# Four positions of a cached page to a partition, and all value pages issued by the sync engine

## The chip, the cores and the metric

The kernel runs on one core of a Trainium2 chip. The metric is the device time of one execution in microseconds (us); 0.001 us is 1 ns. The core has a matrix engine (TensorE, PE in the rows, with its weight loads as PEld), a vector engine (VectorE, DVE), a scalar engine (ScalarE, ACT), GpSimd (POOL) and a sync engine (SP) that issues transfers. Sixteen DMA engines do the transfers. Each engine runs its own instructions in order and waits on semaphores for the others.

## The reference, cut to what matters

One step of a two-layer decoder runs for a prompt of 256 tokens and for 8 sample sequences of 4 new tokens each, which already have 2048 positions in a paged cache. Layer 0 has a gated convolution beside block-sparse attention (MoBA), layer 1 a state-space mixer, and each is followed by a gated FFN. The change touches the attention of the samples only:

```python
cand = cache_k[page_table[:, :n_cand * ppb]]          # 16 pages of 128 positions: 8 blocks of 256
k_mean = jnp.mean(cand..., axis=(2, 4))               # one mean key for a block and head
gate = jnp.einsum('bhqd,bnhd->bhqn', qh, k_mean)
_, sel = lax.top_k(gate, 3)                           # each query attends to 3 of the 8 blocks
s_sel = jnp.einsum('bhqd,bhqkd->bhqk', qh, k_sel) * scale
p = jax.nn.softmax(jnp.concatenate([s_own, s_sel], axis=-1), axis=-1)
out = p[own] @ v_own + p[sel] @ v_sel
```

There are 8 heads of 64 features. A page holds 8 heads x 128 positions x 64 features in float32, 256 KB. The own block has the 4 new tokens alone, since 2048 is a multiple of 256.

## The kernel before, in words

**Pages in SBUF.** All 16 pages of a sequence are loaded, K and V. A slot of the buffer `kv` holds one block, which is two pages: page `half` of the block lies on the partitions `half`, `half + 2`, and so on, and each partition has two neighbouring positions (`j`) of each head, so that a transfer (`load_block`, issued in `load_sequence`, line 479) is made of runs of 2 x 64 float32, 512 bytes. `KVS` = 8 slots hold a sequence. A second buffer `kv2` of the same size lies over the weight ring, which is idle in this stage. The K pages of all sequences go through `kv`. The V pages of sequences 0, 2, 4, 6 and 7 go to `kv`, those of 1, 3 and 5 to `kv2`.

**K stage.** `k_phase` on TensorE takes two blocks a step. It transposes the pages (line 788) into the banks `trb[0]` and `trb[1]`, which ScalarE (line 1271) and VectorE (line 1607) copy to SBUF, and multiplies the queries with them (line 809); the scores of step p - 1 are put between the transposes of step p. Four steps make a sequence. Then VectorE's `move_scores` copies a sequence's scores to `S` (128 partitions of query rows, 4 x 128 columns; two of four row groups belong to one block of a pair, two to the other) and forms each block's sum and maximum (lines 1589 and 1590). SP loads the next sequence's slot as soon as the semaphore `tr_full` says that its two turns are done.

**Gate.** A product with the 0/1 matrix `same` (`same_rows`, line 831) adds rows that belong to one query. `same` has two halves, one for the first and one for the second block of a pair, so gate and denominators each take two matmuls. VectorE chooses the blocks (`choose`) and makes a bias for each row and block pair. ScalarE's `sample_exp(b)` takes the exponential of a sequence's scores, 4 instructions of 128 columns, each with its own bias column and its own row sum (line 1305). ScalarE does this for all 8 sequences in a row, with one copy (`copy_sample(0)`, line 1314) after the fourth, before its part of the prompt's attention begins. The first denominators cover sequences 0 and 1 (`PARTS`), the second the other six. The own tokens' probabilities come after the second, and the last matmul of sequence 0's values (line 933) needs them.

**Values.** For each sequence TensorE turns the probabilities (line 867, after VectorE's diagonal, line 1704), does a step of the prompt's attention, multiplies with V (`values`, line 924, 16 matmuls, four row groups at a time) and turns the output of the sequence before (line 942). VectorE does parts of the convolution in between.

**Who issues V.** SP issues six of the eight slots of a sequence in `load_sequence`; the slots in `ACT_SLOTS`, 3 and 7, are issued by ScalarE. It does so at three places: between its copies in the last part of the K stage (sequence 0), right behind it (sequence 1), and in the value loop ahead of `copy_output` (line 1321, the others). A slot is loaded again when `v_used` says that its matmuls are done. SP's order is: K of all sequences, V of sequences 0 to 6, two weight units, V of sequence 7, the remaining weights. Sequence 7 uses the slots of sequence 6.

Of the kernel before, what the change touches and what calls it, by code (L numbers as in the profile page):

```python
# [27 lines left out]
def hybrid_decoder_kernel(  # L28
# [73 lines left out]
    KVS = 8  # L102

    with ExitStack() as ctx:
# [35 lines left out]
        AT_W = [CC * NT + KVS * H * 2 * DH, HX_SIZE, Z_SIZE - 3272 - W_SIZE]  # L140
# [46 lines left out]
        SM = a.take(10, NB * NBLK // 2)  # L187
# [56 lines left out]
        same = sb("same", [P, 2, P])  # L244
# [117 lines left out]

        def from_rows(bank, j):
            return bank[:, :].rearrange("p (k h j t) -> p k h j t", h=H, j=2, t=T)[:, :, :, j, :]
# [18 lines left out]
        ACT_SLOTS = (KVS // 2 - 1, KVS - 1)  # L383

        IN_KV2 = [b % 2 == 1 and b < NB - 1 for b in range(NB)]
        ARRIVALS = [32 * (IN_KV2[:b + 1].count(True) if IN_KV2[b] else NB + IN_KV2[:b + 1].count(False)) for b in range(NB)]
# [75 lines left out]
        def _(sp):  # L462
# [31 lines left out]
            load_sequence(cache_v, 0, lambda s: sp.wait_ge(tr_full, (NB - 1) * 2 * NBLK + TR_K + 2 * s + 2))  # L494
            sp.wait_ge(*lo[len(units_a) - 1][1])
            load_sequence(cache_v, 1, lambda s: None, second=True)
            with sp.Fori(0, (NB - 4) // 2) as i:
                load_sequence(cache_v, i * 2 + 2, lambda s: sp.wait_ge(v_used, i * 2 * NBLK + (s + 1)))
                load_sequence(cache_v, i * 2 + 3, lambda s: sp.wait_ge(v_used, i * 2 * NBLK + (NBLK + s + 1)), second=True)
            load_sequence(cache_v, NB - 2, lambda s: sp.wait_ge(v_used, (NB - 4) * NBLK + s + 1))  # L500
            sp.wait_ge(v_used, (NB - 2) * NBLK)
            load_units(len(units_a), len(units_a) + 2)
            load_sequence(cache_v, NB - 1, lambda s: sp.wait_ge(v_used, (NB - 2) * NBLK + s + 1))
# [11 lines left out]
        def _(pool):  # L515
# [38 lines left out]
            step(pool.memset(same[:, :, :], 0.0))  # L554
            for first in range(2):
                for second in range(2):
                    part = same[:, first, second * 2 * QT:(second + 1) * 2 * QT].rearrange("p (h j t) -> p h j t", j=2, t=T)
# [89 lines left out]
        def _(pe):  # L647
# [128 lines left out]
            def k_phase():  # L776

                def k_step(i, p, last=False):


                    def turn(p, bp, q):
                        s = 2 * p + bp
                        if q == 0:
                            pe.wait_ge(kv_in[s % KVS], i * 64 + 32 * (s // KVS + 1))

                        pe.wait_ge(tr_dve if q else tr_act, i * 2 * KVS + (TR_K // 2 + s))
                        for hh in range(4):
                            last = pe.transpose(trb[q][:, hh * P:(hh + 1) * P],  # L788
                                                kv[:, s % KVS, 4 * q + hh, :, :].rearrange("p j d -> p (j d)"), ident[:, :])
                        last.then_inc(tr_full, 1)  # L790

                    def scores(p, hh):

                        e, pair = p // 4, p % 4
                        if hh == 0:
# [4 lines left out]
                            pe.wait_ge(tr_act, i * 2 * KVS + (TR_K // 2 + 2 * p + 2))  # L800
                            pe.wait_ge(tr_dve, i * 2 * KVS + (TR_K // 2 + 2 * p + 2))
# [4 lines left out]
                        for bp in range(2):  # L806
                            for q in range(2):
                                g = 2 * bp + q
                                last = pe.matmul(scb[e][g * QT:(g + 1) * QT, pair * P:(pair + 1) * P],  # L809
                                                 QZ[:, e, q, hh * QT:(hh + 1) * QT],  # L810
                                                 KTB[p % 2][:, bp, q, hh * P:(hh + 1) * P],
# [4 lines left out]
                    for part in ("T00", "T01", "S0", "T10", "S1", "T11", "S2", "S3"):  # L816
                        if part[0] == "T" and not (last and p == KVS):
# [6 lines left out]
                with pe.Fori(0, NB // 2 - 1) as i:  # L824
                    for p in range(1, KVS + 1):
                        k_step(i, p)
                for p in range(1, KVS + 1):
                    k_step(NB // 2 - 1, p, last=True)

            def same_rows(first, src, bank, cols, start=True, stop=True):  # L830
                return pe.matmul(bank[:, cols], same[:, first, :], src, start=start, stop=stop)

            def gate():
# [3 lines left out]
                bank = acc_open()  # L837
                n = NB * NBLK // 2
                for first in range(2):
                    last = same_rows(first, SM[:, 0, :], bank, slice(first * n, (first + 1) * n))  # L840
                last.then_inc(acc_full, 1)

            def turn_max():
                pe.wait_ge(d_step, 2)
                pe.transpose(acc_open()[0:NB, 0:P], SM[:, 3, 0:NB], ident[:, :]).then_inc(acc_full, 1)
# [5 lines left out]
            def denominators(part):  # L851
# [3 lines left out]
                same_rows(0, SM[:, 6, cols], bank, cols, stop=False)  # L855
                same_rows(1, SM[:, 6, cols], bank, cols, start=False).then_inc(acc_full, 1)

# [1304 lines left out]
```

## Time and profile before

| | |
|---|---|
| median of 3 runs | 1313.0 us (1312.79 to 1313.16) |
| profiled execution | 1313.06 us |
| its span, first to last instruction | 1311.3 us |
| mean granted TensorE clock | 0.907 of 2.4 GHz |
| busy in the span | PE 89%, DVE 57%, ACT 36%, POOL 4% |
| DMA | 206.03 MB, 157 GB/s over the span; packets: 259628, of which 252157 under 2 KB |
| cached pages | K: 128 issues of 256 KB by SP; V: 96 by SP, 32 by ScalarE |

A row of the timeline gives start and duration in us, the engine, the source line, the operation, what it writes and reads with partitions x elements, and how often it stands there in a row; in brackets is how long the engine was idle before and what it waited for. ACTq and SPq are the instructions with which ScalarE and SP issue transfers. The chain of waits goes back from the last instruction to whatever released each step. A window row gives a stretch, its length, each engine's busy time with its count, the granted clock, the share of time in which the DMA engines were busy (over 1 where packets overlap) and the rate.

### The profile page before, as it was taken

The page shows a single profiled execution, that of the slowest core. Times are in us where ns is not written, and L with a number is a line of the kernel's source. Part 1 is how long each engine was busy: PE and PEld are TensorE (multiplying, and loading weights), DVE is VectorE, ACT ScalarE, POOL GpSimd, SP SyncE. Part 2 cuts the span into 40 slices and gives each one's busy share as a digit, 9 for nine tenths or more (in the row PEclk, how much of TensorE's full clock was granted, in tenths as well). Part 3 has the DMA queues.
Part 4 walks back from the last instruction along what each step waited for, and adds up shares of the span by engine and source line. Part 5 has one row for each costly group of instructions (what it writes and reads, how often), then busy time and mean ns, then how long its engine had stood idle before and what let it go on. Part 6 is the DMA issues. An engine that isn't in the chain of part 4 may idle for free.

```text
span 1311.3 us, 21980 instructions
## 1 busy us (share of the span) xinstructions
PE 1166.7 (89%) x8700; PEld 1009.9 (77%) x8700; DVE 753.0 (57%) x1509; ACT 471.8 (36%) x789; POOL 46.1 (4%) x89
## 2 busy tenths in 40 slices
PE   5999999577887999999797998888978979999997
PEld 4997666334367999999787997665656979999995
DVE  3444555334346665643589987566865465666444
ACT  4232332421143544443455442431224344444431
POOL 3004000000000000000000001110000000000000
PEclk9899999677788999999899997877776989999998
DMA  9373999999973455545333561393002443554510
GB/s 278 99 191 102 269 283 282 257 251 290 263 224 98 129 163 171 169 149 171 110 97 99 176 176 34 109 328 104 9 8 65 129 129 124 166 161 153 168 67 36
DMA packets 259628, 206.03 MB, mean 157 GB/s; under 512 B 8232, under 2 KB 252157, under 8 KB 259487
## 3 DMA queue, kind: packets, MB, share of 16 engines
q1 hardware_dynamic: 237586, 184.83, 47.3%
q0 software_dynamic: 3472, 10.99, 2.7%
q10 hardware_dynamic: 18480, 8.96, 2.6%
q8 instruction: 62, 1.02, 0.3%
q14 instruction: 28, 0.23, 0.1%
HBM read 192.59 MB, written 12.17 MB: 156 GB/s over the span
## 4 chain that ended last, share of the span: by engine, by line
PE 79%; DVE 13%; ACT 2%; DMA 2%; issue 2%; SPq 1%; ACTq 1%; POOL 1%; DVEq 0%; POOLq 0%
PE acc L699 18%; PE acc L701 17%; PE acc L700 17%; PE trb L788 4%; PE scb L675 3%; PE scb L809 2%; PE scb L924 2%; DVE WHL L1539 2%; PE acc L1134 2%; DVE Z L2092 2%; PE trb L867 1%; SPq L479 1%; DVE Y L1846 1%; PE trb L1034 1%; ACT Z L1305 1%
## 5 line engine op out<-in xcount | busy, mean ns | idle before, releaser
L1203 ACT ACTIVATE WHL<-ring 128x1024 fp32r<-128x1024 f32 x224 | 221.2, 1036 | 360.0 <-PE acc L701 360.0
L1539 DVE TENSOR_TENSOR WHL<-ring,WHL 128x1024 fp32r<-128x1024 f32 x224 | 259.7, 1201 | 116.3 <-ACT WHL L1203 116.3
L699 PE MATMUL acc<-HX,WHL 128*128 128x288 f32 x928 | 282.6, 305 | 32.6 <-DVE HX L1530 19.0
L700 PE MATMUL acc<-HX,WHL 128*128 128x288 f32 x928 | 278.6, 300 | 0.0
L701 PE MATMUL acc<-HX,WHL 128*128 128x288 f32 x928 | 278.0, 300 | 0.0
L699 PEld LDWEIGHTS acc<-HX,WHL 128*128 128x128 f32 x928 | 179.6, 194 | 35.9 <-issue 31.6
L700 PEld LDWEIGHTS acc<-HX,WHL 128*128 128x128 f32 x928 | 181.3, 195 | 0.3
L701 PEld LDWEIGHTS acc<-HX,WHL 128*128 128x128 f32 x928 | 180.6, 195 | 0.0
L699 PE MATMUL acc<-G,WHL 128*128 128x288 f32 x480 | 145.3, 303 | 12.2 <-DVE G L1530 7.7
L700 PE MATMUL acc<-G,WHL 128*128 128x288 f32 x480 | 143.4, 299 | 0.0
L701 PE MATMUL acc<-G,WHL 128*128 128x288 f32 x480 | 143.1, 298 | 0.0
L699 PE MATMUL acc<-HID,WHL 128*128 128x288 f32 x352 | 104.8, 298 | 0.0
L700 PE MATMUL acc<-HID,WHL 128*128 128x288 f32 x352 | 103.6, 294 | 0.0
L701 PE MATMUL acc<-HID,WHL 128*128 128x288 f32 x352 | 103.4, 294 | 0.0
L699 PEld LDWEIGHTS acc<-G,WHL 128*128 128x128 f32 x480 | 92.1, 192 | 13.8 <-issue 8.9
L700 PEld LDWEIGHTS acc<-G,WHL 128*128 128x128 f32 x480 | 93.0, 194 | 0.2
L701 PEld LDWEIGHTS acc<-G,WHL 128*128 128x128 f32 x480 | 92.8, 193 | 0.0
L788 PE MATMUL trb<-ident,Z 128*128 128x128 f32 x512 | 77.7, 285 | 7.3 <-DVE Z L1607 5.1
L788 PEld LDWEIGHTS trb<-ident,Z 128*128 128x128 f32 x512 | 54.7, 142 | 27.9 <-issue 14.8
L700 PEld LDWEIGHTS acc<-HID,WHL 128*128 128x128 f32 x352 | 66.5, 189 | 0.2
L701 PEld LDWEIGHTS acc<-HID,WHL 128*128 128x128 f32 x352 | 66.4, 189 | 0.0
L699 PEld LDWEIGHTS acc<-HID,WHL 128*128 128x128 f32 x352 | 66.0, 187 | 0.2
(336 smaller groups left out, 1519.4 us busy)
## 6 DMA issues: line engine op xcount, KB each, us to landing
ring<-in_l_w_in_dram SPq DMA_DIRECT2D x32, 1024.0 KB, 5.3
Z<-in_cache_k_dram SPq DMA_DIRECT2D x128, 256.0 KB, 4.5
ring<-in_l_ffn_gate_dram SPq DMA_DIRECT2D x22, 1024.0 KB, 5.4
ring<-in_l_ffn_up_dram SPq DMA_DIRECT2D x22, 1024.0 KB, 5.3
ring<-in_l_ffn_down_dram SPq DMA_DIRECT2D x16, 1024.0 KB, 5.2
Z<-in_cache_v_dram SPq DMA_DIRECT2D x60, 256.0 KB, 5.6
ring<-in_l_w_out_dram SPq DMA_DIRECT2D x12, 1024.0 KB, 7.5
ring<-in_cache_v_dram SPq DMA_DIRECT2D x36, 256.0 KB, 6.1
```

The source lines that it names most:

```text
L479: sp.dma_start(dst, src).then_inc(arrived, 16)
L675: pe.matmul(stat[:, 0:NT], ones[:, :], SQ[:, n_sq[0] % 4, :], start=(count == 0), stop=(count == total - 1)).then_inc(sq_used, 1)
L699: pe.matmul(out, w[:, 0, at:at + P], rhs[:, k, 0, :], start=(k == 0), stop=False)
L700: pe.matmul(out, w[:, 0, at:at + P], rhs[:, k, 1, :], start=False, stop=False)
L701: last = pe.matmul(out, w[:, 1, at:at + P], rhs[:, k, 0, :], start=False, stop=(k == kdim - 1))
L788: last = pe.transpose(trb[q][:, hh * P:(hh + 1) * P], kv[:, s % KVS, 4 * q + hh, :, :].rearrange("p j d -> p (j d)"), ident[:, :])
L809: last = pe.matmul(scb[e][g * QT:(g + 1) * QT, pair * P:(pair + 1) * P], QZ[:, e, q, hh * QT:(hh + 1) * QT], KTB[p % 2][:, bp, q, hh * P:( ...
L924: last = pe.matmul(bank[g * QT:(g + 1) * QT, :], S[:, b, i // 4, g * QT:(g + 1) * QT], (kv2 if IN_KV2[b] else kv)[:, s, :, j, :], start=(i ...
L1134: pe.matmul(bank[rows, t * P:(t + 1) * P], XDT[:, gp, t, cols], SEG[:, hh, t * P:(t + 1) * P], start=True, stop=True)
L1203: act.activation(WHL[part_of[i]][:, i % 2, 0, half], ring[:, u % R, half], ACT.Copy).then_inc(w_hi, 1)
L1539: dve.tensor_tensor(w[:, i % 2, 1, half], ring[:, unit_of[i] % R, half], w[:, i % 2, 0, half], ALU.subtract).then_inc(w_lo, 1)
L2092: last = dve.tensor_scalar(SEG[0:rows, hh, cols], bank[0:rows, cols], tc[0:rows, t, AC + h:AC + h + 1], 0.0, ALU.subtract, ALU.min)
```

## The change

A slot holds four pages in place of two, and `KVS` becomes 4. Page g of a slot lies on the partitions g, g + 4, and so on, with four neighbouring positions of each head, so a run is 4 x 64 float32, 1024 bytes. The buffer keeps its size and the number of transfers stays 16 to a sequence. A slot is waited for and released as a whole. In the K stage a step now takes one slot: two transposes for each `jp`, the pair of positions, in place of two blocks. So the 128 columns of a score tile hold two blocks, told apart by the partition: columns run (q, f, g) with f the block and g the page within it. The sums and maxima are taken over q and g for each f, and an exponential covers the 64 columns of one block: 8 instructions a sequence in place of 4. All arrays per block have 64 columns in place of 32. `same` needs one half only, so gate and denominators take one matmul. ScalarE's `load` and its three places go; SP issues all slots.

```diff
-    KVS = 8
+    J4 = 4
+    KVS = NPAGES // J4
-        kv = a.take(KVS, H, 2, DH)
-        kv2 = Area(ring[:, :, :].rearrange("p r n -> p (r n)")).take(KVS, H, 2, DH)
-        S = a.take(NB, NBLK // 2, P)
+        kv = a.take(KVS, H, J4, DH)
+        kv2 = Area(ring[:, :, :].rearrange("p r n -> p (r n)")).take(KVS, H, J4, DH)
+        S = a.take(NB, KVS, P)
...
-        def load_block(cache, page, s, second=False):
+        def load_page(cache, page, s, g, second=False):
             dst, arrived = (kv2, kv2_in) if second else (kv, kv_in)
-            return [(dst[half:P:2, s, :, :, :],
-                     cache[ds(page[half], 1), :, :, :].rearrange("o h (q j) d -> q (o h) j d", j=2),
-                     arrived[s]) for half in range(2)]
+            return (dst[g:P:J4, s, :, :, :], cache[ds(page, 1), :, :, :].rearrange("o h (q j) d -> q (o h) j d", j=J4), arrived[s])
+        def of_block(columns, f):
+            return columns.rearrange("p (q f g) -> p f q g", f=2, g=2)[:, f, :, :]
...
                 for s in range(KVS):
-                    if cache is cache_k or s not in ACT_SLOTS:
-                        wait(s)
-                        for dst, src, arrived in load_block(cache, page[2 * s:2 * s + 2], s, second):
-                            sp.dma_start(dst, src).then_inc(arrived, 16)
+                    wait(s)
+                    for g in range(J4):
+                        dst, src, arrived = load_page(cache, page[J4 * s + g], s, g, second)
+                        sp.dma_start(dst, src).then_inc(arrived, 16)
...
-                load_sequence(cache_k, i + 1, lambda s: sp.wait_ge(tr_full, i * 2 * NBLK + (TR_K + 2 * s + 2)))
+                load_sequence(cache_k, i + 1, lambda s: sp.wait_ge(tr_full, i * 2 * NBLK + (TR_K + 4 * s + 4)))
...
-                    def turn(p, bp, q):
-                        s = 2 * p + bp
-                        if q == 0:
-                            pe.wait_ge(kv_in[s % KVS], i * 64 + 32 * (s // KVS + 1))
+                    def turn(p, jp, q):
+                        if jp == 0 and q == 0:
+                            pe.wait_ge(kv_in[p % KVS], i * 32 * J4 + 16 * J4 * (p // KVS + 1))
...
                             last = pe.transpose(trb[q][:, hh * P:(hh + 1) * P],
-                                                kv[:, s % KVS, 4 * q + hh, :, :].rearrange("p j d -> p (j d)"), ident[:, :])
+                                                kv[:, p % KVS, 4 * q + hh, 2 * jp:2 * jp + 2, :].rearrange("p j d -> p (j d)"), ident[:, :])
...
-                bank = acc_open()
-                n = NB * NBLK // 2
-                for first in range(2):
-                    last = same_rows(first, SM[:, 0, :], bank, slice(first * n, (first + 1) * n))
-                last.then_inc(acc_full, 1)
+                pe.matmul(acc_open()[:, 0:NB * NBLK], same[:, :], SUMS, start=True, stop=True).then_inc(acc_full, 1)
...
-                    if last and s - KVS in ACT_SLOTS:
-                        act.wait_ge(tr_full, i * 4 * KVS + (TR_K + 2 * s + 2))
-                        load(cache_v, 0, s % KVS)
...
-                for m in range(NBLK // 2):
-                    at = b * NBLK // 2 + m
-                    ins = act.activation(S[:, b, m, :], S[:, b, m, :], ACT.Exp, bias=SM[:, 4, at:at + 1], scale=SCALE,
-                                         accum_out=SM[:, 5, at:at + 1])
+                for m in range(NBLK):
+                    at = b * NBLK + m
+                    scores = of_block(S[:, b, m // 2, :], m % 2)
+                    ins = act.activation(scores, scores, ACT.Exp, bias=EXPB[:, at:at + 1], scale=SCALE,
+                                         accum_out=DENS[:, at:at + 1])
...
-                after = {NB - 3: None, NB - 2: NB - 1, NB - 1: None}.get(b, b + 2)
-                for s in ACT_SLOTS:
-                    if after is not None:
-                        act.wait_ge(v_used, b * NBLK + s + 1)
-                        load(cache_v, after, s, IN_KV2[after])
                 copy_output(b)
...
-                    of_b = S[:, ds(i * 2 + e, 1), :, :].rearrange("p o m c -> p (o m) c")
-                    dve.tensor_reduce(SM[:, 0, ds(i * NBLK + e * (NBLK // 2), NBLK // 2)], of_b, AX.X, ALU.add)
+                    of_b = S[:, ds(i * 2 + e, 1), :, :].rearrange("p o m (q f g) -> p (o m) f q g", f=2, g=2)
+                    dve.tensor_reduce(SUMS[:, ds(i * 2 * NBLK + e * NBLK, NBLK)].rearrange("p (m f) -> p m f", f=2), of_b, AX.XY, ALU.add)
```

## Rows read from the trace of the kernel before

**Rows 1.** The page's chain that ended last, share of the span by engine.
```profile
PE 79%; DVE 13%; ACT 2%; DMA 2%; issue 2%; SPq 1%; ACTq 1%; POOL 1%; DVEq 0%; POOLq 0%
```

**Rows 2.** Timeline of the K stretch: start us, us, engine, line, operation, [idle before].
```profile
127.08 1.09 PE L788 MATMUL trb<-ident,Z 128*128 128x128 f32 x8
...
130.56 1.09 PE L788 MATMUL trb<-ident,Z 128*128 128x128 f32 x8
...
228.54 1.36 PE L788 MATMUL trb<-ident,Z 128*128 128x128 f32 x8
228.92 1.83 ACTq L1264 DMA_DIRECT2D Z<-in_cache_v_dram  x2
...
231.60 0.63 PE L788 MATMUL trb<-ident,Z 128*128 128x128 f32 x4 [1.34 <-ACT Y L1271]
...
233.68 1.09 PE L788 MATMUL trb<-ident,Z 128*128 128x128 f32 x8
```

**Rows 3.** Chain in order of time, gate stretch: start us, us, what.
```profile
241.36 1.05 PE acc L831 x4
...
249.97 3.08 ACT Z L1305 x16
...
257.94 6.15 ACT Z L1305 x32
...
264.53 0.62 PE acc L831 x4
...
266.81 1.05 PE scb L933 x2
```

**Rows 4.** Waits, 270 to 375 us: total us, times, longest us.
```profile
ACT Y L1321 <- issue: 29.2, 5, 6.8
...
PEld scb L924 <- DMA Z<-in_cache_v_dram: 12.0, 5, 3.8
```

**Rows 5.** Chain in order of time, last sequence's values.
```profile
345.98 1.41 PE scb L924 x8
347.49 0.63 SPq L479
...
351.49 0.67 SPq L479
...
360.51 5.69 DMA Z<-in_cache_v_dram
```

**Rows 6.** Lines 479 and 470 (min/median/max ns), and DMA issues with median landing.
```profile
L479 SPq DMA_DIRECT2D Z<-in_cache_v_dram x60: 604/622/2463, 227.7 to 360.5; - x60
...
DMA to landing us min/median/max: 3.1/4.9/9.7
...
L470 SPq DMA_DIRECT2D ring<-in_l_w_out_dram x12: 367/370/1654, 338.3 to 1022.1; - x12
...
Z<-in_cache_k_dram SPq DMA_DIRECT2D x128, 256.0 KB, 4.5
```

**Rows 7.** Windows: busy time by engine, TensorE clock, DMA share, GB/s.
```profile
340.00:346.00 6.00, 4.49 (x25) 3.21 (x29) 2.90 (x8) 1.36 (x5) 0.00 (x0) 0.77 1.05 344
356.00:364.00 8.00, 5.16 (x16) 0.58 (x16) 0.00 (x0) 0.00 (x0) 0.00 (x0) 0.57 1.19 294
```

**Rows 8.** Timeline of ScalarE around its exponentials.
```profile
257.28 0.66 ACT L1314 ACTIVATE Z<-trb 128x256 f32<-128x256 f32 x2 [1.16 <-PE trb L867]
...
290.15 0.40 ACT L1288 ACTIVATE SQ<-SQ,small 128x128 f32<-128x128 f32 x1 [1.77 <-DVE small L1736]
...
290.55 0.49 ACT L1290 ACTIVATE SQ<-SQ,small 128x256 f32<-128x256 f32 x1
```

**Rows 9.** Timeline of VectorE's reductions and of TensorE behind them.
```profile
136.10 0.68 DVE L1590 TENSOR_REDUCE Z<-Z  x1
...
137.44 0.66 PE L788 MATMUL trb<-ident,Z 128*128 128x128 f32 x4 [0.79 <-DVE Z L1607]
...
245.53 0.69 DVE L1648 TENSOR_REDUCE small<-Z 128x64 f32<-128x512 f32 x1
```

More of the change, by code:

```diff
@@ L186, in hybrid_decoder_kernel @@
         DG = a.take(2, P)
-        SM = a.take(10, NB * NBLK // 2)
+        SM = a.take(15, NB * NBLK // 2)
         CUP = a.take(CA, NP + 2)
@@ L361, in hybrid_decoder_kernel @@
         stored = sem("stored")
+        SUMS, MAXS, BIAS, EXPB, DENS = (SM[:, 2 * i:2 * i + 2, :].rearrange("p a k -> p (a k)") for i in range(5))
+        RMAX, DEN = SM[:, 10, :], SM[:, 11, :]
+        OWN_S_ROWS, OWN_E_ROWS, OWN_P_ROWS = (SM[0:2 * QT, i, :] for i in range(12, 15))
         def from_rows(bank, j):
@@ L553, in _ @@
             marks["own"] = n[0]
-            step(pool.memset(same[:, :, :], 0.0))
+            step(pool.memset(same[:, :], 0.0))
             for first in range(2):
                 for second in range(2):
-                    part = same[:, first, second * 2 * QT:(second + 1) * 2 * QT].rearrange("p (h j t) -> p h j t", j=2, t=T)
+                    part = same[:, second * 2 * QT:(second + 1) * 2 * QT].rearrange("p (h j t) -> p h j t", j=2, t=T)
                     for j in range(2):
@@ L816, in k_step @@
                     for part in ("T00", "T01", "S0", "T10", "S1", "T11", "S2", "S3"):
-                        if part[0] == "T" and not (last and p == KVS):
+                        if part[0] == "T" and not (last and p == NBLK):
                             turn(p, int(part[1]), int(part[2]))
@@ L824, in k_phase @@
                 with pe.Fori(0, NB // 2 - 1) as i:
-                    for p in range(1, KVS + 1):
+                    for p in range(1, NBLK + 1):
                         k_step(i, p)
-                for p in range(1, KVS + 1):
+                for p in range(1, NBLK + 1):
                     k_step(NB // 2 - 1, p, last=True)
-            def same_rows(first, src, bank, cols, start=True, stop=True):
-                return pe.matmul(bank[:, cols], same[:, first, :], src, start=start, stop=stop)
             def gate():
@@ L917, in values @@
                     pe.wait_ge(o_copied, b - 1)
-                for i in range(2 * NBLK):
-                    blk, j = i // 2, i % 2
-                    s = blk
+                for i in range(KVS * J4):
+                    s, j = i // J4, i % J4
                     if j == 0:
                         pe.wait_ge((kv2_in if IN_KV2[b] else kv_in)[s], ARRIVALS[b])
-                    g = i % 4
-                    last = pe.matmul(bank[g * QT:(g + 1) * QT, :], S[:, b, i // 4, g * QT:(g + 1) * QT],
+                    last = pe.matmul(bank[j * QT:(j + 1) * QT, :], S[:, b, s, j * QT:(j + 1) * QT],
                                      (kv2 if IN_KV2[b] else kv)[:, s, :, j, :],
-                                     start=(i < 4), stop=(i >= 2 * NBLK - 4 and g != 0))
-                    if j == 1:
+                                     start=(s == 0), stop=(s == KVS - 1 and j != 0))
+                    if j == J4 - 1:
                         last.then_inc(v_used, 1)
@@ L1634, in choose @@
                 bank = take()
-                by_b = gates.rearrange("p (b m f) -> p b m f", m=n, f=2)
-                for first in range(2):
-                    last = dve.tensor_copy(by_b[:, :, :, first],
-                                           bank[:, first * NB * n:(first + 1) * NB * n].rearrange("p (b m) -> p b m", m=n))
-                free(last)
+                free(dve.tensor_copy(gates, bank[:, 0:NB * NBLK]))
                 dve.wait_ge(acc_free, n_acc[0])
@@ L1648, in choose @@
                 link(dve.tensor_reduce(rank, BEATS[:, 0, :].rearrange("p (k i) -> p k i", i=NBLK), AX.X, ALU.add))
-                for first in range(2):
-                    rows = slice(first * 2 * QT, (first + 1) * 2 * QT)
-                    last = dve.tensor_scalar(BIAS[rows, :].rearrange("p (b m) -> p b m", m=n),
-                                             rank[rows, :].rearrange("p (b m f) -> p b m f", m=n, f=2)[:, :, :, first],
-                                             TOPK - 0.5, NEG, ALU.is_gt, ALU.mult)
-                link(last)
+                link(dve.tensor_scalar(BIAS, rank, TOPK - 0.5, NEG, ALU.is_gt, ALU.mult))
             def row_max():
```

82 lines of the change are left out of this document (35 added, 47 removed).

## The prediction

> **What bounds the kernel now.** I read the page's chain of waits first, because the time changes only where that chain changes. TensorE carries 79% of it, DMA and the queues that issue DMAs a few per cent [rows 1]. The change touches the cached pages alone, so I followed the chain in order of time through their three stretches: turning and scoring the K pages (118 to 239 us), gate and exponentials (239 to 267), and the value products (267 to 371).
>
> In the K stretch the chain is TensorE with the copies of ScalarE and VectorE; no wait on a DMA is in it. Steps of two blocks begin 3.48 us apart (127.08 and 130.56), but 5.14 us apart at the one in which ScalarE issues two value DMAs: the next copy of ScalarE comes late and TensorE sits 1.34 us for it [rows 2].
>
> In the gate stretch ScalarE's exponentials stand on the chain twice, 8 instructions (16 entries with the accumulator reads) for 3.08 us and 16 for 6.15 us, so 0.385 us for each of 32; the own-token product that ends sequence 0 (line 933) comes only after them [rows 3].
>
> In the value stretch the reader should look for DMA waits of TensorE's line 924: five, 12.0 us in all. ScalarE sits 29.2 us in five places ahead of its output copy, line 1321, because it is issuing loads there [rows 4]. That isn't on the chain: TensorE reads the copy of sequence b only after the value products of b+1, a sequence later. The five waits belong to the last sequence. Its pages go into the buffer of sequence 6, so no load can start before sequence 6's products (345.98) free a slot. The first issue is at 347.49, the last at 360.51, and that one lands 5.69 us later, at 366.20 [rows 5]. The kernel ends later by as much as this landing does.
>
> **The change part by part.**
>
> *ScalarE's loads go.* The delayed K step costs 5.14 - 3.48 = 1.66 us [rows 2]: **-1.7**. With it gone, the next in line is the ordinary ping-pong of TensorE and copies, as in the other steps. In the value loop the removal is worth 0: its 29.2 us are covered by the value products, as said; were that cover gone, up to 6.8 us for a sequence would show [rows 4].
>
> *SP issues the missing 32 loads.* An issue holds SP 0.604 us at least [rows 6], and the steps from 347.49 to 351.49 show five in 4.0 us, 0.80 us apart [rows 5]. Four more for each of eight sequences add 3.2 us to SP's queue. Behind them stand the next sequence's loads, and the weights after sequence 6 and 7. Sequences 0 to 6 have two buffers and are loaded about a sequence ahead; SP already issues all 128 K loads of this size at 16 to a sequence, and TensorE does not wait there [rows 6]. So 0 there.
>
> *The coarser slot.* A K slot is now four pages and comes free after four turns in place of two, so up to half a step (1.7 us) later; it is needed three steps (10.4 us) after that. Four issues at 0.80 us and the median landing of 4.9 us [rows 6] make 8.1 us. It fits with 2.3 us to spare: 0. If it failed, TensorE would wait at each sequence.
>
> *The last sequence's load.* Slot 0 is released by the same group of four matmuls, so the first issue stays at 347.49. Sixteen issues on one queue put the last at 347.49 + 15 x 0.80 = 359.5; the smallest and the median landing, 3.1 and 4.9 us [rows 6], give 362.6 to 364.4, middle 363.4, against 366.20: **-2.8**. This holds only if the transfers keep up. While sequence 7 arrives alone in 512-byte packets the DMA moves 294 GB/s, while 1 KB weight packets arrive alone 344 GB/s [rows 7]. The new packets are 1 KB. At 344 GB/s 4.19 MB take 12.2 us, just under the issue time of 12.8. Bounds: at 294 GB/s 14.3 us, last landing 347.49 + 3.1 or 4.9 + 15/16 x 14.3 = 364.0 to 365.8, middle -1.3 and at worst -0.4; if issues fell to the 0.37 us of a weight load [rows 6], the transfer alone would decide, 347.49 + 3.1 + 11.4 = 362.0, -4.2. I take -2.8: the weight packets are the nearest row, since they have the new size.
> The Trainium skill speaks against this term (DMA: Bandwidth & Descriptors, Specifications): it puts the smallest transfer for line rate at 512 B, so the old packets would be there already and the term would be -1.3. Here rows 7 disagree, 294 against 344 GB/s.
>
> *Twice the exponentials.* Two blocks now share a partition's 128 columns, interleaved in pairs, and each block needs its own bias and its own sum. So 64 instructions of 64 columns replace 32 of 128. The same form at 128 and 256 columns takes 0.40 and 0.49 us [rows 8]: 0.0007 us a column, the rest fixed. Sixty-four columns fewer save 0.045 us, so 0.385 becomes 0.34. Now the series runs from 249.97 to 257.94 + 6.15 = 264.09, 14.1 us, of which some 1.8 us are a copy and a wait for TensorE's turn (line 1314 waits 1.16 us) [rows 3, 8]. With 64 x 0.34 = 21.8 us plus the copy's 0.66 us there is no such wait any more, since the turn ends before ScalarE is through with sequence 3: 22.4 us, **+8.3**. Nothing hides it, as the chain goes from the exponentials to the last denominators and line 933. Bounds: cost wholly by columns, 0.193 us each, adds 0; no saving by fewer columns, 64 x 0.385 + 0.66 = 25.3, adds 11.2. I take 8.3, by the nearest form.
>
> *Matrix `same`.* Gate and denominators need one matmul in place of two. The gate's pair takes 1.05 us on the chain, the later denominators' 0.62 us [rows 3]; half of each goes: **-0.8** (bounds 0 and -0.8; the gate's has twice the columns). The first denominators lie beside the longer exponentials: 0. VectorE loses two small copies and gets wider small arrays: 0, within 0.3 either way.
>
> *VectorE's two reductions* of a sequence's scores read the same 512 elements, in pairs out of four. TensorE already waits 0.79 us for VectorE behind them [rows 9], so any growth is paid eight times. A reduction with 64 groups of 8 takes 0.69 us, as the present one with 4 groups of 128 (0.68) [rows 9], so many small groups cost nothing: I take 0. Upper bound: twice as slow, 16 x 0.6 = 9.6 us.
>
> Sum: -1.7 - 2.8 + 8.3 - 0.8 = +3.0 us. The profiled execution took 1313.06 us (span 1311.3, 1.8 around it), 0.06 above the median 1313.0. So **1316.1 us**.
>
> **Rivals.**
>
> *No real gain or loss: fewer columns save more.* The columns' share of the exponential could be larger than the two prompt rows say. At 0.28 us 64 take 17.9 + 0.66, +4.5, and the sum is -0.8: 1312.3. For it: the slope rests on one pair of rows, of another sequence of instructions. Against: they have the same form.
>
> *Faster.* The exponentials cost by columns alone. Below 0.24 us an instruction they add under 2 us, and the savings of 5.3 us win: at 0.22 us 64 take 14.1 + 0.66, +0.7, so 1308.5. From 0.26 us (+3.2, sum -2.1) it is no longer outside what can be told. Against it: 0.09 us for 128 columns more [rows 8].
>
> *Packets gain nothing,* tail -1.3: 1317.6. For it is only that no cached page was seen at 1 KB.
>
> *The strided columns are slow* on ScalarE and VectorE: exponentials stay at 0.385 (+11.2 in place of 8.3) and each of 16 reductions grows by 0.3 us (+4.8): 1323.8. No row reads two of four elements.
> The Trainium skill (SBUF: State Buffer, Door 1, the note on cachelines) charges each step to a new 16-byte line, but calls two hits per line enough; pairs of fp32 are exactly two, so it stands at that edge. No run here shows it yet.
>
> *The larger K slot starves TensorE,* if landings approach the longest, 9.7 us [rows 6]: 12.9 us against 10.4, 2.5 us at each of perhaps three sequences, 1323.6. Against: no K wait on a DMA today.
>
> *It doesn't do what it says* would mean packets that stay at 512 B; the time would be that of the third rival.
>
> **How the numbers follow.** A measurement of this kernel can tell about 0.2% from no change, 2.6 us: faster is under 1310.4, slower over 1315.6. Chances: forecast 0.46 (own range 1313.5 to 1318.5), cheaper columns 0.17, faster 0.09, packets 0.13, strided 0.11, starved 0.04. The forecast splits about 0.28 slower to 0.18 same; packets, strided and starved are slower. Slower 0.56, same 0.35, faster 0.09. A range from 1311.0 to 1320.5 leaves out the faster rival and the two dearest in part, 2 in 10.
>
> **What will show it.** In the profile after: line 1305's successor 64 times at about 0.34 us apart, back to back for 22 us; the step at 228 us as long as the others; one issuing queue for cached pages, issues 0.8 us apart in the last sequence without longer ones between; 340 GB/s or more while it lands; the last landing some 16 us after the first issue, not 18.7; reductions still 0.68 us. I am wrong if the exponentials come nearer than 0.28 us apart, if the reductions lengthen, or if TensorE waits on a DMA in the K stretch.

## The result, and the profile after

The changed kernel takes 1319.34 us (median of 10 runs, 1315.2 to 1323.58), the kernel before, beside it, 1311.84 us (10 runs): ratio 1.0061, 95% interval 1.0045 to 1.0078. So it is slower by 0.6%: 7.5 us between the medians, 8.0 us as the ratio has it. The forecast was 1316.1 us, 3.0 us above before. The sign and the main cause came out as predicted; the size is more than twice the forecast, and one term, the last sequence's load, came out with the wrong sign. The profiled execution of after took 1321.48 us (span 1319.7), 8.4 us above that of before.

The page's chain by engine, the answer to [rows 1]:

```profile
PE 78%; DVE 13%; ACT 3%; DMA 2%; issue 2%; SPq 1%; ACTq 1%; POOL 1%; DVEq 0%; POOLq 0%
```

Only ScalarE's share grew, from 2% to 3%. The rest must be read stretch by stretch, as in the prediction.

**K stretch** (answers to [rows 2]). The timeline of TensorE's turns, at the place where ScalarE used to issue two loads:

```profile
228.34 0.66 PE L793 MATMUL trb<-ident,Z 128*128 128x128 f32 x4 [0.54 <-DVE Z L1585]
229.50 1.36 PE L793 MATMUL trb<-ident,Z 128*128 128x128 f32 x8
231.16 0.66 PE L793 MATMUL trb<-ident,Z 128*128 128x128 f32 x4
...
233.26 1.09 PE L793 MATMUL trb<-ident,Z 128*128 128x128 f32 x8
```

The 1.34 us of waiting for ScalarE's late copy is gone, and the step that took 5.14 us takes 3.76 (229.50 to 233.26). The whole stretch runs from the stage's first step (GpSimd, at 110.82 us before and 112.03 after) to a pause that ends it in both chains, before and after:

```profile
239.00 2.36 issue
```
```profile
238.50 2.35 issue
```

It went from 128.2 to 126.5 us. The other kernels below without ScalarE's loads take 125.5 to 126.7 us for it, so one profile tells this gain only to about 1 us. VectorE's two reductions for a sequence took 0.686 and 0.676 us, against 0.68 to 0.69 in [rows 9].

**Gate and exponentials** (answers to [rows 3]). The chain in order of time:

```profile
240.85 0.42 PE acc L839 x2
...
248.71 10.68 ACT Z L1288 x64
259.38 0.54 ACT Z L1297 x2
259.92 10.71 ACT Z L1288 x64
...
273.42 1.91 PE scb L928 x2
```

Each "x64" is 32 exponentials with their accumulator reads. They now stand back to back for 21.9 us; before, the same series took 14.1. From the first exponential to sequence 0's own-token product it is 24.7 us against 16.8. The gate, from the end of that pause to the first exponential, went from 8.61 to 7.86 us. Grouped by line:

```profile
L1288 ACT ACTIVATE Z<-Z x64: 336/340/355, 248.6 to 270.2; 128x64 f32<-128x64 f32 x64
```

These are minimum, median and maximum in ns: 0.340 us, and on the chain one follows the other every 10.68 / 32 = 0.334 us.

**Last sequence** (answers to [rows 5]). The chain in order of time:

```profile
353.99 1.60 PE scb L919 x8
...
355.74 0.62 SPq L485
...
356.56 1.45 SPq L485
...
367.62 0.60 SPq L485
...
368.41 4.83 DMA Z<-in_cache_v_dram
...
373.29 1.94 PE scb L919 x8
...
383.01 2.00 ACT HX L1364 x6
```

I measure this tail from the start of sequence 6's value products to ScalarE's first copy of the layer's next stage (HX). Its end in the chain of before:

```profile
366.24 1.07 PE scb L924 x8
...
371.77 2.66 ACT HX L1386 x8
```

Before it ran from 345.98 to 371.77, 25.8 us; after from 353.99 to 383.01, 29.0 us. The last page landed 19.25 us after the start of the tail (before 20.2), and what follows the landing grew from 5.57 to 9.77 us. Why it grew is in the waits of TensorE's weight loads, from the timeline:

```profile
366.58 0.20 PEld L919 LDWEIGHTS scb<-Z 128*32 128x32 f32 x8 [3.89 <-DMA Z<-in_cache_v_dram]
...
369.66 0.20 PEld L919 LDWEIGHTS scb<-Z 128*32 128x32 f32 x8 [2.88 <-DMA Z<-in_cache_v_dram]
...
373.28 0.20 PEld L919 LDWEIGHTS scb<-Z 128*32 128x32 f32 x8 [3.42 <-DMA Z<-in_cache_v_dram]
```

and in the windows of the tail (columns as in [rows 7]):

```profile
356.00:362.00 6.00, 5.65 (x51) 2.58 (x43) 1.61 (x5) 0.61 (x2) 0.00 (x0) 1.00 0.62 194
362.00:368.00 6.00, 2.48 (x16) 0.39 (x16) 1.14 (x4) 1.34 (x5) 0.00 (x0) 0.78 0.97 311
368.00:374.00 6.00, 3.17 (x16) 0.41 (x16) 0.00 (x0) 0.00 (x0) 0.00 (x0) 0.50 0.94 306
```

TensorE's weight loads wait three times for a slot of 1 MB, 2.9 to 3.9 us at a time; its matmuls stand still for 2.98, 1.14 and 1.69 us there. The granted clock falls from 1.00 (2.4 GHz) to 0.50 (1.2 GHz) meanwhile, and what comes after the landing, until HX, is done near half speed (0.53 from 373.2 to 383 us): eight matmuls take 1.94 us, where before took 1.07 for them.

**Where 8.4 us came from**, in the two profiles: K -1.7, gate -0.75, exponentials +7.9, tail +3.2, and +1.4 from the start of sequence 0's own-token product to sequence 6's values (79.2 to 80.6 us). Of this 1.4 us, 0.86 is that product itself, 1.91 us in place of 1.05 [rows 3]: the granted clock was 0.50 from 270 to 276 us, and 1.00 from 266.8 to 268 before. All kernels here with 64 exponentials show 1.91 or 1.92 us for it, the others 1.04 to 1.41, so it goes with the longer series. The sum is +10.1. The stages outside the change give -1.6 (+1.2 ahead of the K stretch, -2.8 behind the tail); other profiles here differ as much (935.9 to 939.7 us behind the tail).

### The profile page after: what moved, and what is told of

Read it like the earlier page. It is cut to its first block, busy times and chain, and to the rows that moved or that the text cites. A ratio compares the mean times of both kernels' runs of the same rounds, so it can differ in the third digit from the quotient of the medians.

```text
span 1319.7 us, 21978 instructions
## 1 busy us (share of the span) xinstructions
PE 1164.3 (88%) x8694; PEld 1010.0 (77%) x8694; DVE 753.2 (57%) x1507; ACT 480.9 (36%) x853; POOL 46.1 (3%) x89
## 4 chain that ended last, share of the span: by engine, by line
PE 78%; DVE 13%; ACT 3%; DMA 2%; issue 2%; SPq 1%; ACTq 1%; POOL 1%; DVEq 0%; POOLq 0%
PE acc L705 18%; PE acc L707 17%; PE acc L706 17%; PE trb L793 4%; PE scb L681 3%; PE scb L814 3%; DVE WHL L1517 2%; PE scb L919 2%; PE acc L1129 2%; DVE Z L2060 2%; ACT Z L1288 2%; DMA ring<-in_state_ssm_dram 1%; PE trb L864 1%; SPq L485 1%; DVE Y L1814 1%
## 5 line engine op out<-in xcount | busy, mean ns | idle before, releaser
L793 PEld LDWEIGHTS trb<-ident,Z 128*128 128x128 f32 x512 | 54.9, 142 | 26.2 <-issue 11.5
```

Source lines behind the costliest of these rows:

```text
L793: last = pe.transpose(trb[q][:, hh * P:(hh + 1) * P], kv[:, p % KVS, 4 * q + hh, 2 * jp:2 * jp + 2, :].rearrange("p j d -> p (j d)"), iden ...
```

## The experiments

My theory: the layout costs twice, by 64 exponentials and by the tail's lower clock, and the issuing change by itself gains. The first four kernels take these apart.

**The issuing change alone** (e1): the slots and the arithmetic of before, SP issues all pages.

```diff
-                    if cache is cache_k or s not in ACT_SLOTS:
-                        wait(s)
-                        for dst, src, arrived in load_block(...):
+                    wait(s)
+                    for dst, src, arrived in load_block(...):
...
-                for s in ACT_SLOTS:
-                    if after is not None:
-                        act.wait_ge(v_used, b * NBLK + s + 1)
-                        load(cache_v, after, s, IN_KV2[after])
```

> One part of the change alone: two positions to a partition as before, but SP issues all value pages. Theory (the loss comes from the exponentials and from TensorE's clock in the last sequence, not from the queue): the delayed K step goes, -1.7 us, the last sequence's load stays bound by its 512-byte packets at about 294 GB/s, so about 1310 us against 1311.8 of before. Rival (one queue is what makes the changed kernel slow): the last landing comes 2 to 3 us later, 1313 us or more.

1307.16 us, ratio 0.9978 (0.9959 to 0.9997). K 125.6 us, first exponential to line 932 16.8 us, tail 24.0 us. So the rival is out. The gain, 2.9 us by the ratio, is more than the 1.8 us of the theory, because the tail, which it had left as it was, got 1.8 us shorter too. A window of this tail:

```profile
357.00:363.00 6.00, 3.16 (x12) 0.43 (x12) 0.00 (x0) 0.00 (x0) 0.00 (x0) 1.00 1.18 299
```

The chain there, in order of time:

```profile
345.71 0.63 SPq L478
...
357.74 5.29 DMA Z<-in_cache_v_dram
363.07 0.62 PE scb L923 x2
...
367.76 2.66 ACT HX L1372 x8
```

And TensorE's timeline, two of its slots:

```profile
359.49 1.05 PE L923 MATMUL scb<-Z 128*32 128x512 f32 x4 [0.78 <-DMA Z<-in_cache_v_dram]
...
361.29 1.05 PE L923 MATMUL scb<-Z 128*32 128x512 f32 x4 [0.74 <-DMA Z<-in_cache_v_dram]
```

Two things follow. With 512-byte packets the last page is in 363.03 - 345.71 = 17.3 us after the first issue; with 1 KB packets it was 373.24 - 355.74 = 17.5 in after, where one issue lasted 1.45 us, and 16.8 in e3, e4 and e5, which have after's load without an issue that long. So on one queue the larger packets bought about half a microsecond. And with slots of 512 KB TensorE works 1.05 us of every 1.8 us and keeps 1.00 of its clock (1.00 from 351 to 357 us too), though it waits for the same transfers.

**The layout alone** (e2): four positions, and ScalarE issues the same pages as before.

```diff
+        ACT_SLOTS = (1, 3)
...
-                    for g in range(J4):
+                    for g in range(J4 if cache is cache_k or s not in ACT_SLOTS else 2):
...
+                for s in ACT_SLOTS:
+                    if after is not None:
+                        act.wait_ge(v_used, b * KVS + s + 1)
+                        load(cache_v, after, s, IN_KV2[after])
```

> The other part alone: four positions to a partition, but ScalarE issues the same eighth and sixteenth of a sequence's blocks as before (pages 6, 7, 14 and 15). Theory: the exponentials stay doubled; the delayed K step comes back (+1.7 us), the last sequence lands 1 to 3 us earlier on two queues: 1317 to 1320 us, close to the changed kernel's 1319.3. Rival (one queue makes it slow): 1313 us or less.

1319.49 us, ratio 1.0063 (1.0037 to 1.0089). K 127.8 us, so ScalarE's loads cost the K stretch 1.3 us again; exponentials 24.7 us as in after. The tail was 24.5 us, shorter than I had foreseen. The first issue in the chain, and the weight loads of the last two slots in the timeline:

```profile
356.92 0.64 SPq L486
```
```profile
371.29 0.16 PEld L920 LDWEIGHTS scb<-Z 128*32 128x32 f32 x8 [3.89 <-DMA Z<-in_cache_v_dram]
...
372.80 0.28 PEld L920 LDWEIGHTS scb<-Z 128*32 128x32 f32 x8 [1.35 <-DMA Z<-in_cache_v_dram]
```

The last page was in 15.9 us after the first issue, 1.6 us earlier than in after, as expected, and 2.8 us earlier than in before, which shares the load between the same two queues in 512-byte packets (18.7). The last two slots came within 1.5 us of each other, and the clock fell late (1.00 from 364 to 370 us, 0.72 in the six after). So the layout alone is as slow as the whole change, and the issuing change, worth 2.9 us in the old layout, is worth nothing between the medians of the new one (1319.49 and 1319.34). What the tail costs depends on how the slots arrive.

**The clock of the tail** (e3): after, with TensorE given work while it waits.

```diff
                     if j == 0:
+                        if b == NB - 1:
+                            if s == 0:
+                                pe.wait_ge(o_copied, b)
+                            for _ in range(2 if s == 0 else 3):
+                                pe.matmul(scb[0][:, 0:3 * P], ones[:, :], tri3..., start=True, stop=True)
                         pe.wait_ge((kv2_in if IN_KV2[b] else kv_in)[s], ARRIVALS[b])
```

> The changed kernel with two or three extra matmuls into a free bank ahead of each slot of the last sequence, while TensorE waits for it. Theory (TensorE's clock fell to 1.2 GHz in these waits, so that the work after the last landing takes 9.7 us where it took 5.6 us before): the granted clock stays at 2.4 GHz and that stretch takes 5.5 to 6 us, about 1315.5 us in all. Rival (the stretch is longer for another reason, such as later weights): still over 9 us, 1319 us or more.

1316.53 us, ratio 1.0041 (1.0023 to 1.006). Windows of the tail:

```profile
364.00:370.00 6.00, 6.00 (x29) 2.43 (x28) 0.00 (x0) 0.00 (x0) 0.00 (x0) 1.00 0.99 313
370.00:376.00 6.00, 5.76 (x63) 3.21 (x61) 1.75 (x5) 0.97 (x3) 0.00 (x0) 1.00 1.07 358
```

Its chain in order of time:

```profile
351.85 1.63 PE scb L924 x8
...
365.46 4.96 DMA Z<-in_cache_v_dram
370.46 1.07 PE scb L924 x8
...
376.00 2.66 ACT HX L1369 x8
```

The extra matmuls compute nothing that is used, and the landing moves little (18.6 us after the tail's start, 19.25 in after). The clock stays at 1.00, the eight matmuls take 1.07 us again, and from the landing to HX it is 5.58 us in place of 9.77. The profile shows the mechanism; in the times the gain is 2.8 us and its interval overlaps that of after, so they only agree with it.

**Thirty-two exponentials** (e4): after with one exponential for 128 columns. It leaves out every second block's bias and sum.

```diff
-                for m in range(NBLK):
-                    at = b * NBLK + m
-                    scores = of_block(S[:, b, m // 2, :], m % 2)
+                for m in range(KVS):
+                    at = b * NBLK + 2 * m
+                    scores = S[:, b, m, :]
...
+            link(dve.memset(DENS, 0.0))
```

> The changed kernel with 32 exponentials of 128 columns in place of 64 of 64: every second block's bias and sum is left out. Theory: the exponentials span about 13 to 14 us in place of 21.7, all of it on the chain, so 7 to 8 us less, about 1312 us. Rival (the chain would be held by the first value products anyway, which end some 14 us after the exponentials' start): at most 4 us less, 1315 us or more.

1309.6 us, ratio 0.9988 (0.997 to 1.0006). Its chain:

```profile
248.82 3.08 ACT Z L1288 x16
...
255.71 0.66 ACT Z L1297 x2
256.36 6.15 ACT Z L1288 x32
...
265.04 1.15 PE scb L928 x2
```

This is [rows 3] again, in the new layout: 16.2 us to line 928 in place of 24.7. The whole loss of the change is gone with it (9.7 us between the medians), although the tail here is still the slow one, 28.7 us. The product behind the series takes 1.15 us, in place of 1.91. So the doubled exponentials are the main cause. This kernel takes away the doubling and the interleaved columns together; that the interleaving by itself is free isn't tested, but 0.340 us for 64 columns fits 0.389 for 128 and 0.714 for 512 contiguous ones (e4, e5: 0.00085 us a column, so 0.335).

**Fewer exponentials without leaving anything out** (e5): VectorE adds each block's bias to the scores (two instructions a sequence), and one exponential covers a sequence's 512 columns, with the row's maximum as its bias.

```diff
+            def mask_scores(b):
+                for f in range(2):
+                    part = S[:, b, :, :].rearrange("p m (q f g) -> p m f q g", f=2, g=2)[:, :, f, :, :]
+                    off = BIAS.rearrange("p (b m f) -> p b m f", m=KVS, f=2)[:, b, :, f]
+                    last = dve.tensor_tensor(part, part, off..., ALU.add)
...
-                for m in range(NBLK):
...
-                    ins = act.activation(scores, scores, ACT.Exp, bias=EXPB[:, at:at + 1], scale=SCALE,
-                                         accum_out=DENS[:, at:at + 1])
+                scores = S[:, b, :, :].rearrange("p m c -> p (m c)")
+                act.activation(scores, scores, ACT.Exp, bias=RMAX[:, NB + b:NB + b + 1], scale=SCALE,
+                               accum_out=DEN[:, b:b + 1])
```

> The changed kernel with one exponential of 512 columns for a sequence: VectorE adds the mask to the scores first, two instructions of 256 elements for a sequence, and ScalarE's row sum gives the denominator at once. Theory (the doubled exponentials are the loss): from the first exponential to the own product of sequence 0 it takes 11 to 13 us where it took 24.7, so about 12 us less, near 1307 us. Rival (VectorE's masks take the exponentials' place on the chain): 18 us or more for that stretch, 1313 us or more.

1307.4 us, ratio 0.9962 (0.9945 to 0.9979); to line 929 12.6 us, both as the theory had them. An exponential of 512 columns takes 0.714 us (median of 8), a VectorE addition of 256 columns 0.417.

**The last load on two queues** (e7): ScalarE issues slots 2 and 3 of the last sequence.

```diff
+                if b == NB - 2:
+                    act.wait_ge(ld_pages, 16)
+                    for s in (2, 3):
+                        page = page_numbers(nc.scalar.engine, NB - 1, J4 * s, J4)
+                        act.wait_ge(v_used, b * KVS + s + 1)
+                        for g in range(J4):
+                            dst, src, arrived = load_page(cache_v, page[g], s, g)
+                            act.dma_start(dst, src).then_inc(arrived, 16)
```

> The changed kernel, but ScalarE issues the second half of the last sequence's slots, beside SP. Theory (SP's issue time, 16 times 0.79 us, sets the last landing in the changed kernel, since 1 KB packets move faster than that): the last landing comes 2 to 3 us earlier after the last sequence's first issue, near 15 us instead of 17.5, and TensorE's clock stays low, so 2 to 3 us in all. Rival (the transfer sets it, at some 320 GB/s): the landing moves by less than 1 us.

1319.28 us, ratio 1.006 (1.0036 to 1.0085). My theory missed: the last slot was ready at 371.2, 17.6 us after SP's first issue at 353.58, no earlier than on one queue, as the rival had it. SP's queue in the timeline:

```profile
353.58 7.06 SPq L485 DMA_DIRECT2D Z<-in_cache_v_dram  x8
360.73 3.89 SPq L476 DMA_DIRECT2D ring<-in_l_w_out_dram  x2
```

TensorE's weight load for the second slot:

```profile
368.65 0.20 PEld L919 LDWEIGHTS scb<-Z 128*32 128x32 f32 x8 [5.61 <-DMA Z<-in_cache_v_dram]
```

SP is through by 360.6 and goes on to weights, which share the DMA with ScalarE's value pages (350 GB/s between 366 and 372, not all of it values). The second slot, which one queue had in after 366.58 - 355.74 = 10.8 us, took 15.1 here. Is it the weights?

**The weights held back** (e10): e7, and SP waits for slots 2 and 3 before its next weight.

```diff
+            for s in (2, 3):
+                sp.wait_ge(kv_in[s], ARRIVALS[NB - 1])
             load_units(len(units_a) + 2, len(units))
```

> The last sequence's slots 0 and 1 on SP, 2 and 3 on ScalarE, as in e7_last_two_queues, but SP issues no weight until ScalarE's two slots have landed. In e7 SP went on to 1 MB weight loads at 360.73, and the last page was in 17.6 us after the first issue. Theory: the weights took a share of the DMA from the value pages. Without them 4.19 MB at 345 GB/s take 12.2 us, and with the first landing the last page is in 13.5 to 15 us after the first issue; from values(6) to HX 23 to 24.5 us in place of 26.5. The time falls by up to 2.5 us against after, less what the weights lose that now come some 7 us later. Rival: two queues that alternate land the last page late by themselves; then it stays at 17 us or more and the tail at 26 us.

1319.05 us, ratio 1.0054 (1.0034 to 1.0074): no gain. SP's wait ended before 369.54, 16.2 us after the first issue at 353.37, between what the theory and the rival said, so the weights had taken about 1.4 us, if two single profiles can tell that. The tail is the rival's. TensorE got little of it, as its weight load for the second slot shows:

```profile
367.84 0.20 PEld L921 LDWEIGHTS scb<-Z 128*32 128x32 f32 x8 [5.41 <-DMA Z<-in_cache_v_dram]
```

and the windows of that stretch:

```profile
361.00:365.00 4.00, 1.29 (x8) 0.19 (x8) 1.11 (x4) 1.84 (x6) 0.00 (x0) 0.75 1.06 364
365.00:369.00 4.00, 1.16 (x8) 0.40 (x12) 0.03 (x1) 0.00 (x0) 0.00 (x0) 0.50 0.79 250
```

With slots 0 and 1 on one queue and 2 and 3 on the other, slots 1 to 3 fill side by side, so slot 1 comes late and 2 and 3 right behind it. From 367.84 on TensorE has 24 matmuls to do, 5.35 us at a clock near 0.50, and the tail is 26.2 us, as in e7 (26.5). The DMA did move 364 GB/s for a while, above the 311 of after.
The Trainium skill (DMA: Bandwidth & Descriptors, "Issuing engines are not separate DMA queues") says that transfers issued by several engines interleave on the same 16 DMA engines, and that a second issuer saves only the issuing time. These two runs agree: the issues end 4 us earlier (8.9 us after the first one in e7, 13.3 in after), and the last page lands at best 1.3 us earlier (e10; 0.6 against the 16.8 us of e3, e4 and e5). In e2, where ScalarE issued half of slots 1 and 3, it was 1.6 us (0.9).

**Combinations.** The mask in the layout of before, one VectorE addition of 512 columns a sequence, SP issuing all (e8):

> Two positions to a partition, SP issues all, and one exponential of 512 columns for a sequence with the mask added by VectorE (one instruction of 512 elements for a sequence). Theory: the stretch from the first exponential to the own product of sequence 0 takes 11 to 13 us where it takes 16.8, so about 5 us less than the same kernel without it, 0.994 of the kernel before. Rival (the first value products set that stretch's end as well): 1 us less or nothing.

1303.0 us, ratio 0.9938 (0.9918 to 0.9959), the lowest of all kernels here and what the theory had; to line 933 12.8 us, and a tail that keeps its clock (1.00 from 350 to 368 us). Its chain:

```profile
249.49 1.53 ACT Z L1297 x4
...
253.06 3.44 PE trb L867 x16
256.51 3.57 PE scb L924 x32
...
262.29 1.41 PE scb L933 x2
```

After the first two sequences the exponentials are off the chain: TensorE's turns and products are on it, and the other six sequences' exponentials run beside them.

The mask with four positions, two queues and two extra matmuls a slot (e9), and with two queues and held weights (e11):

> Four positions to a partition with the mask added by VectorE, the last sequence's load on two queues, and two extra matmuls ahead of each of its slots to keep TensorE's clock. Theory: with the three causes of the loss gone the larger packets pay: about 12 us for the exponentials, 5 for the clock and 2 for the landing less than the changed kernel, near 1300 us and faster than the two-position version. Rival (the layout itself costs, for instance in the score reductions or the K stage): not faster than the two-position version with the same mask.

> Four positions, the mask added by VectorE and one exponential a sequence (as e5_mask_four: tail 25.3 us, 0.9962), with the last sequence on two queues and the weights held back behind it (as e10). Theory: the last page is in 13.5 to 15 us after the first issue, not 16.5, the tail is 23 to 24 us, and the ratio is 0.993 to 0.996, as e8_mask_two_sp (0.9938). Rival: the landing stays, or the weights that come later cost what is won; then 0.996 or above.

1305.18 us, 0.9947 (0.9927 to 0.9966), and 1305.77 us, 0.9961 (0.9943 to 0.9979). Neither beats e8, and neither is told apart from e5; e9's forecast, near 1300 us and faster than two positions, missed. In e9 the extra matmuls wait for ScalarE's output copy, which stands behind its eight issues, and begin only at 349.36 us, 11 us into the tail; from there they pace the slots (one every 2.6 us, tail 27.2 us). In e11 the tail was 26.0 us, so nothing of the forecast 23 to 24 came. No version with four positions came out faster than the two-position one with the same arithmetic; the intervals of e5, e9 and e11 all overlap e8's, so it isn't shown to be faster than they are either.

## Why the prediction was right, and where it was wrong

*The forecast as a whole.* The change was forecast at +3.0 us and measured at +7.5, and 1319.34 lies outside the forecast's own range (1313.5 to 1318.5) and inside the wider one (1311.0 to 1320.5). Part of that is luck: beside after, the kernel before took 1311.84 and not 1313.0, and 7.5 us on 1313.0 would be 1320.5, the range's edge.

*ScalarE's loads in the K step, -1.7:* -1.7 in the profile, 1.4 of it in the step itself (5.14 us before, 3.76 after). e1 shows it alone (K 125.6 us, so -2.6), and e2 gives most of it back (127.8). Between profiles the stretch differs by about 1 us, so the gain is shown and its size only to about 1 us.

*Twice the exponentials, +8.3:* +7.9. The estimate of 0.34 us for 64 columns, from the slope between two other widths, met the 0.340 measured, and the series was 0.5 us shorter than worked out, since on the chain they are 0.334 us apart and the copy took 0.54 us. e4 takes it away: 8.5 us in the profile and 9.7 between medians. This term alone sets the sign. What it left out is the 0.86 us by which the product behind the series got longer at the lower clock. "Cheaper columns" and "faster" fall with it: both needed less than 0.28 us.

*Matrix `same`, -0.8:* the gate gained 0.75, of which 0.63 is its product ([rows 3] has 1.05 us for four entries, after 0.42 for two). But e1 keeps both matmuls and is quick as well, as its chain shows:

```profile
237.83 0.62 PE acc L830 x4
```

The granted clock was 0.50 from 241 to 243 us in before, 0.91 from 240 to 243 in after and 0.92 from 237 to 240 in e1. So one matmul less is worth some 0.2 us, and the rest of the 0.63 came with the clock. The later denominators gained nothing: two entries took 0.61 us at a clock of 0.50 (270 to 276 us), four 0.62 at 1.00 before (264 to 268). The term's size came out by luck.

*Reductions, coarser K slot, SP's longer queue, 0 each:* 0.68 us still, no wait of TensorE on a DMA in the K stretch, and none for sequences 0 to 6. "Strided" and "starved" fall. The Trainium skill notes that two hits per 16-byte line are enough (SBUF — State Buffer, Door 1). The trace agrees: pairs out of four cost ScalarE and VectorE nothing that these rows show.

*The last sequence's load, -2.8:* this is the step that failed; the tail measured +3.2. Two things were wrong in it.
First the size of the landing: -1.0, not -2.8 (by the term's own numbers -2.7: the middle of 362.6 and 364.4 is 363.5). I took 344 GB/s for 1 KB packets against 294 for the old ones [rows 7]. But SP issues one page of 262,144 bytes every 0.786 us, which is 333 GB/s at most; the windows above show 311 and 306 GB/s, not the 340 that I named as a sign. One issue lasted 1.45 us, and the last page took 4.83 us to land, the upper end of the 3.1 to 4.9 that I took the middle of. And e1 lands its 512-byte packets in 17.3 us, so most of the gain on one queue is not the packets'. In before, ScalarE's share went with them: the last page came 18.7 us after the first issue, and one issue of SP lasted 2.31 us. Neither alone accounts for it: without the share and with the old packets (e1) it is 17.3 us, with the share and the new packets (e2) 15.9. I had worked out that transfer and issue times were close (12.2 and 12.8 us) and then credited the gain to the packets. The rival "packets gain nothing" had the landing nearly right (-1.3); the clock was in neither sum.
Second, a step that wasn't in the sum: with slots of 1 MB on one queue TensorE's weight loads wait 2.9 to 3.9 us at a time, and the clock falls to 0.50 before the last products. That is 9.77 - 5.58 = 4.2 us behind the landing, by after and e3. [rows 7] already showed 0.57 in the tail of before, whose weight loads waited up to 3.8 us for slots of 512 KB on two queues [rows 4]; there the clock was back before the landing (the eight matmuls behind it took 1.07 us). I read the row's rate and not its clock. The Trainium skill describes such a kernel (TensorE: Matmul & The Clock Gate, "HAM oscillation — how this bites in real kernels"): the matmuls of a slice take less time than the wait for the next one, and each slice starts at the low clock. After agrees with it (1.9 us of matmuls between weight-load waits of 2.9 to 3.9 us), and e1, with 1.05 us of matmuls and 0.65 to 0.8 us between them, doesn't lose its clock.

What stays open: the tail of a single profile varies by how the slots happen to arrive (e2 24.5 us, after 29.0, e5 25.3 with after's load), so the share of the clock in the median isn't pinned: e3 won 2.8 us between the medians, the profiles of after and e3 show 4.2. Whether 1 KB packets are worth something where one queue doesn't limit them rests on two single profiles: with the load shared, 15.9 us in e2 against 18.7 in before. In the K stretch, from 130 to 225 us, the DMA's busy share fell from 1.00 at 279 GB/s to 0.90 at 288, and no time came of it. Why the issuing change gains 2.9 us in the old layout and none in the new one isn't shown either.

## What to carry to other kernels

Before making a layout coarser, count the instructions that the new grouping multiplies: here each of 32 small exponentials became two at 87% of its price, and that outweighed all that the transfers could give. Where a last load has no other work beside it, a slot's size and the queue that fills it also set how long TensorE rests between slots, so the granted clock of that stretch belongs in the sum, beside GB/s. And ask which of issue and transfer is the bound before crediting a gain to larger packets.

## What the runs showed of the hardware that was not expected

An exponential with a row sum took 0.340, 0.389 and 0.714 us for 64, 128 and 512 columns of 128 partitions (after, e4, e5): on the chain, accumulator reads included, eight of 64 columns take 2.67 us and one of 512 takes 0.77.
A 256 KB load was issued every 0.79 us whether it had 512-byte runs (e1, 16 in 12.85 us) or 1 KB runs (after, 16 in 13.27 us with one issue of 1.45).
The landing of the last page is set by neither issuing nor rate alone: with two whole slots on each of two queues (e7, e10) the issues ended 4 us earlier and the last page came 0 to 1.3 us earlier, while the second slot came 4 us later (15.1 and 14.5 us after the first issue, 10.8 on one queue). With half of two slots on the second queue (e2) the last page came 1.6 us earlier.
A matmul product can take longer for what stands ahead of it: sequence 0's own-token product took 1.91 us behind 64 exponentials (clock 0.50) and 1.05 behind 32 in before (clock 1.00).
